# A 1-core decoder-layer kernel: smaller first loads and a new order of transposes and blocks at the start, and other PSUM banks and a split last tile at the out/FFN transition

## The edit

At the front, x is loaded as columns 0 to 511, 512 to 1023 and 1024 to 2047 for each half of the tokens, and the first two slabs as halves between them; parameters of the state-space branch and the constants are asked for later. The first slabs are rounded and subtracted in parts. The order of transposes, matmul blocks and roundings is changed, three `warm` calls stand where six did, and the third slab is rounded before the last four pairs of `xT` are made. VectorE's set-up work of the state-space branch starts six slabs later, and that of ScalarE four. At the transition, the last tile for t = 1 gets its last two slabs in two column halves, the second half in bank 0; all eight banks take turned rows, so all transposes of t = 0 stand before those of t = 1; the early FFN blocks use banks 2 and 3.

```diff
 
...
         early_hi, early_lo, early_used = sem("early_hi"), sem("early_lo"), sem("early_used")
         h_shift, normed_act = sem("h_shift"), sem("normed_act")
...
         in_ident, in_cst, in_ssm, in_small, in_rows, in_gb = sem("in_ident"), sem("in_cst"), sem("in_ssm"), sem("in_small"), sem("in_rows"), sem("in_gb")
         out_stored = sem("out_stored")
...
             "lnrow_hi", "lnrow_lo", "split_done", "s_ready", "s_psum", "s_copied", "diag_ready", "x_psum", "out_act"))
...
-            def load_x(n):
-                t, cut = n % 2, slice(n // 2 * SLAB, n // 2 * SLAB + SLAB)
-                sy.dma_start(xrow[:, t, cut], x_v[:, t, cut]).then_inc(in_x[n], 16)
+            def load_x(n, c0, c1):
+                t = n % 2
+                sy.dma_start(xrow[:, t, c0:c1], x_v[:, t, c0:c1]).then_inc(in_x[n], 16)
+
+            def load_half(n, s, h, done):
+                cut = slice(h * 512, h * 512 + 512)
+                sy.dma_start(raw[:, s:s + 1, cut], slabs[n:n + 1, :, cut].rearrange("a p n -> p a n")).then_inc(done, 16)
 
             def first_slab(n, s):
                 sy.dma_start(raw[:, s:s + 1, :], slabs[n:n + 1].rearrange("a p n -> p a n")
@@ -333,27 +341,34 @@
             def front_load(v):
                 load(v - FRONT0, v % RING, lo_dve, v - (RING - 1))
             sy.dma_start(cst[:, 0:P], consts[:, 0:P]).then_inc(in_ident, 16)
-            load_x(0)
-            load_x(1)
-            first_slab(0, 2)
-            first_slab(2, 3)
-            load_x(2)
-            load_x(3)
+            for t in range(2):
+                load_x(t, 0, 512)
+            load_half(0, 2, 0, first_raw)
+            for t in range(2):
+                load_x(2 + t, 512, 1024)
+            load_half(0, 2, 1, raw_ready[2])
+            load_half(2, 3, 0, second_raw)
+            load_half(2, 3, 1, raw_ready[3])
+            for t in range(2):
+                load_x(4 + t, 1024, D)
             for s in range(2):
                 sy.sem_inc(raw_ready[s], 16)
                 first_slab(1 + 2 * s, s)
+            front_load(6)
+            front_load(7)
             sy.dma_start(sp[:, 0:3, :], ssm).then_inc(in_ssm, 16)
+            front_load(8)
             sy.dma_start(cst[:, P:C_N], consts[:, P:C_N]).then_inc(in_cst, 16)
-            front_load(6)
-            sy.dma_start(bpar[:], ssm_b).then_inc(in_small, 16)
-            front_load(7)
-            sy.dma_start(cP[:], ssm_c).then_inc(in_small, 16)
-            front_load(8)
-            sy.dma_start(col[:], cols).then_inc(in_small, 16)
-            sy.dma_start(posi[:], pos.to_broadcast([P, TOK])).then_inc(in_small, 16)
             front_load(9)
             for n in range(8):
                 front_load(10 + n)
+                if n == 0:
+                    sy.dma_start(bpar[:], ssm_b).then_inc(in_small, 16)
+                if n == 1:
+                    sy.dma_start(col[:], cols).then_inc(in_small, 16)
+                    sy.dma_start(posi[:], pos.to_broadcast([P, TOK])).then_inc(in_small, 16)
+                if n == 2:
+                    sy.dma_start(cP[:], ssm_c).then_inc(in_small, 16)
...
                     ac.wait_ge(slab_used, v - (RING - 1))
-                first = FRONT0 if isinstance(i, int) and i == 0 and start + k == FRONT0 else 0
-                nc.scalar.activation(whi[:, s, :], raw[:, s, :], ACT.Copy).then_inc(hi_ready, 1 + empty + first)
-
+                nc.scalar.activation(whi[:, s, :], raw[:, s, :], ACT.Copy).then_inc(hi_ready, 1 + empty)
+            def round_part(s, c0, c1):
+                return nc.scalar.activation(whi[:, s, c0:c1], raw[:, s, c0:c1], ACT.Copy)
+
+            def first_high(n):
+
+                if n == 0:
+                    ac.wait_ge(first_raw, 16)
+                    round_part(2, 0, 512).then_inc(first_hi, 1)
+                elif n == 1:
+                    ac.wait_ge(raw_ready[2], 16)
+                    round_part(2, 512, 768).then_inc(first_hi, 1)
+                else:
+                    round_part(2, 768, 1024).then_inc(hi_ready, 1 + FRONT0)
+
+            def second_high(n):
+
+                if n == 0:
+                    ac.wait_ge(second_raw, 16)
+                    round_part(3, 0, 512).then_inc(second_hi, 1)
+                else:
+                    ac.wait_ge(raw_ready[3], 16)
+                    round_part(3, 512, 1024).then_inc(hi_ready, 1)
 
             for k in range(8):
                 ac.wait_ge(xt_psum, k + 1)
                 nc.scalar.activation(xT[:, 2 * k:2 * k + 2, 0, :],
                                      ps[:, 2 + k % 6, :].rearrange("p (a t) -> p a t", a=2), ACT.Copy).then_inc(xt_hi, 1)
-                if k in (1, 3):
-                    high(0, FRONT0, FRONT_PER, k // 2)
-            for k in (2, 3):
-                high(0, FRONT0, FRONT_PER, k)
-
-            ac.wait_ge(in_ssm, 16)
-            ac.wait_ge(in_cst, 16)
-            nc.scalar.activation(sp[:, 2, :], sp[:, 2, :], ACT.Exp).then_inc(ssm_exp, 1)
+                if k in (1, 2, 3):
+                    first_high(k - 1)
+                if k == 3:
+                    second_high(0)
+                    second_high(1)
+                    high(0, FRONT0, FRONT_PER, 2)
+            high(0, FRONT0, FRONT_PER, 3)
...
-            high(0, FRONT0, FRONT_PER, RING)
-            high(0, FRONT0, FRONT_PER, RING + 1)
-            front_copy(0, 0, 0)
+            for e in range(2):
+                high(0, FRONT0, FRONT_PER, RING + 2 * e)
+                high(0, FRONT0, FRONT_PER, RING + 2 * e + 1)
+                front_copy(0, e, e)
+
+            ac.wait_ge(in_ssm, 16)
+            ac.wait_ge(in_cst, 16)
+            nc.scalar.activation(sp[:, 2, :], sp[:, 2, :], ACT.Exp).then_inc(ssm_exp, 1)
+            high(1, FRONT0, FRONT_PER, RING)
+            high(1, FRONT0, FRONT_PER, RING + 1)
+            front_copy(1, 0, 2)
 
             ac.wait_ge(ssm_phase, 1)
             nc.scalar.activation(sp[:, 3, :], sp[:, 3, :], ACT.Exp).then_inc(ssm_exp, 1)
-            high(0, FRONT0, FRONT_PER, RING + 2)
+            high(1, FRONT0, FRONT_PER, RING + 2)
             ac.wait_ge(ssm_phase, 2)
             nc.scalar.activation(sp[:, 5, :], theta[:, 0:PAIRS], ACT.Sin, scale=TWO_PI).then_inc(ssm_trig, 1)
...
-            high(0, FRONT0, FRONT_PER, RING + 3)
-            front_copy(0, 1, 1)
-
-            with ac.Fori(1, 4) as i:
+            high(1, FRONT0, FRONT_PER, RING + 3)
+            front_copy(1, 1, 3)
+
+
+            with ac.Fori(2, 4) as i:
...
-                nc.scalar.activation(tmp[:, k % 4, :], ps[:, 2 + (k // 2) % 6, (k % 2) * TOK:(k % 2 + 1) * TOK], ACT.Identity,
+                nc.scalar.activation(tmp[:, k % 4, :], ps[:, H_BANK[k // 2], (k % 2) * TOK:(k % 2 + 1) * TOK], ACT.Identity,
...
-                    nc.scalar.activation(tmp[:, 1, :], ps[:, 4 if first and e == 1 else 0, 0:TOK], ACT.Silu).then_inc(ffn_silu, 1)
+                    nc.scalar.activation(tmp[:, 1, :], ps[:, (2 + 2 * e) if first else 0, 0:TOK], ACT.Silu).then_inc(ffn_silu, 1)
...
             def turn_x(k, t):
-                pe.wait_ge(in_x[k // 4 * 2 + t], 16)
+                pe.wait_ge(in_x[min(k // 2, 2) * 2 + t], 16)
...
-            for t in range(2):
-                for k in range(4):
-                    turn_x(k, t)
-            warm(6)
+            for k0 in (0, 2):
+                for t in range(2):
+                    for k in (k0, k0 + 1):
+                        turn_x(k, t)
+                if k0 == 0:
+                    warm(3)
 
 
             pe.wait_ge(xt_lo, 2)
+            def turn_pairs(k0):
+                for k in (k0, k0 + 1):
+                    for t in range(2):
+                        turn_x(k, t)
+
+            pe.wait_ge(first_lo, 1)
+            fold_tile(0, 2, 0, xT, range(0, 4), True, False)
+            pe.wait_ge(xt_lo, 3)
+            pe.wait_ge(first_lo, 2)
+            fold_tile(0, 2, 4, xT, range(4, 6), False, False)
+            pe.wait_ge(xt_lo, 4)
             pe.wait_ge(lo_dve, FRONT0 + 1)
-            fold_tile(0, FRONT0, 0, xT, range(0, 4), True, False)
-            for k in (4, 5):
-                for t in range(2):
-                    turn_x(k, t)
-            pe.wait_ge(xt_lo, 4)
-            fold_tile(0, FRONT0, 4, xT, range(4, 8), False, False).then_inc(slab_used, 1 + FRONT0)
-            for k in (6, 7):
-                for t in range(2):
-                    turn_x(k, t)
+            fold_tile(0, 2, 6, xT, range(6, 8), False, False).then_inc(slab_used, 1 + FRONT0)
+            pe.wait_ge(second_lo, 1)
+            fold_tile(1, 3, 0, xT, range(0, 4), True, False)
+            turn_pairs(4)
             pe.wait_ge(lo_dve, FRONT0 + 2)
-            fold_tile(1, FRONT0 + 1, 0, xT, range(0, 8), True, False).then_inc(slab_used, 1)
+            fold_tile(1, 3, 4, xT, range(4, 8), False, False).then_inc(slab_used, 1)
+            turn_pairs(6)
+            pe.wait_ge(xt_lo, 6)
+            pe.wait_ge(lo_dve, FRONT0 + 3)
```

(184 more changed lines are left out.)

## What the kernel has to compute

```python
z = h @ w_in[l]
u_ssm, c_q, c_kv, k_rope_raw, gate_logits = jnp.split(z, split_at, axis=-1)
...
mix = (g_ssm * ssm_out + g_mla * mla_out) @ w_out[l]
h = layer_norm(DEEPNORM_ALPHA * h + mix, ln1_g[l], ln1_b[l])

ffn = (jax.nn.silu(h @ w_ffn_gate[l]) * (h @ w_ffn_up[l])) @ w_ffn_down[l]
h = layer_norm(DEEPNORM_ALPHA * h + ffn, ln2_g[l], ln2_b[l])
```

## Baseline

| | |
|---|---|
| median of 3 runs | 1328.84 us (1328.02 to 1329.03) |
| the profiled execution | 1328.52 us |
| its span in the trace | 1326.3 us |
| TensorE matmul (PE) busy | 1315.8 us, 99% |
| TensorE weight load (PEld) busy | 1241.9 us, 94% |
| VectorE (DVE) busy | 836.4 us, 63% |
| ScalarE (ACT) busy | 649.2 us, 49% |
| granted TensorE clock, mean | 1.0 |
| HBM read | 248.08 MB, 189 GB/s over the span |

### Profiler output for the unedited kernel

How to read it: one execution, slowest core, us unless ns; L and a number is a source line. 1 busy time by engine, 2 the same in 40 slices (tenths; PEclk the granted TensorE clock), 3 DMA queues, 4 the chain that set the end, 5 groups by cost and what they waited for, 6 DMA issues and landing times.

```text
span 1326.3 us, 28044 instructions
## 1 busy us (share of the span) xinstructions
PE 1315.8 (99%) x10944; PEld 1241.9 (94%) x10944; DVE 836.4 (63%) x1232; ACT 649.2 (49%) x910; POOL 23.0 (2%) x50
## 2 busy tenths in 40 slices
PE   9999999999999999999999999999999999999998
PEld 8999999999999998879999999999999998888886
DVE  6787868687785776477565655555555546545545
ACT  5566557474656544365444444444444453334332
POOL 0022000000010000000000000000000000000000
PEclk9999999999999999999999999999999999999999
DMA  8656455445466776744666666666666676656563
GB/s 288 206 189 193 145 173 161 159 141 179 146 168 203 259 231 203 248 161 152 198 190 192 192 196 195 190 190 194 195 196 190 206 238 196 197 178 206 176 210 106
DMA packets 79773, 253.19 MB, mean 191 GB/s; under 512 B 16544, under 2 KB 17504, under 8 KB 79584
## 3 DMA queue, kind: packets, MB, share of 16 engines
q1 hardware_dynamic: 78160, 251.43, 60.1%
q0 software_dynamic: 1408, 0.63, 0.2%
q10 hardware_dynamic: 144, 0.26, 0.1%
HBM read 248.08 MB, written 2.10 MB: 189 GB/s over the span
## 4 chain that ended last, share of the span: by engine, by line
PE 97%; DVE 1%; ACT 1%; DMA 0%; issue 0%; SPq 0%; DVEq 0%; ACTq 0%
PE ps L895 22%; PE ps L897 22%; PE ps L896 22%; PE ps L907 9%; PE ps L908 9%; PE ps L909 9%; PE ps L1093 1%; PE ps L1140 1%; PE ps L1089 1%; DMA xrow<-x 0%; PE ps L1034 0%; DVE wlo L475 0%; PE ps L1075 0%; PE ps L1048 0%; PE ps L1056 0%; PE ps L1141 0%
## 5 line engine op out<-in xcount | busy, mean ns | idle before, releaser
L475 DVE TENSOR_TENSOR wlo<-raw,whi 128x1024 fp32r<-128x1024 f32 x450 | 546.8, 1223 | 335.2 <-ACT whi L519 333.0
L519 ACT ACTIVATE whi<-raw 128x1024 fp32r<-128x1024 f32 x450 | 477.0, 1062 | 523.9 <-PE ps L897 317.8
L896 PE MATMUL ps<-hT,whi 128*128 128x256 f32 x1376 | 378.4, 275 | 0.0
L897 PE MATMUL ps<-hT,wlo 128*128 128x256 f32 x1376 | 378.4, 275 | 0.0
L895 PE MATMUL ps<-hT,whi 128*128 128x256 f32 x1376 | 378.4, 275 | 0.0
L896 PEld LDWEIGHTS ps<-hT,whi 128*128 128x128 f32 x1376 | 258.3, 188 | 0.0
L897 PEld LDWEIGHTS ps<-hT,wlo 128*128 128x128 f32 x1376 | 258.3, 188 | 0.0
L895 PEld LDWEIGHTS ps<-hT,whi 128*128 128x128 f32 x1376 | 258.3, 188 | 0.0
L895 PE MATMUL ps<-xT,whi 128*128 128x256 f32 x784 | 220.6, 281 | 0.7 <-DVE wlo L475 0.6
L897 PE MATMUL ps<-xT,wlo 128*128 128x256 f32 x784 | 216.4, 276 | 0.0
L896 PE MATMUL ps<-xT,whi 128*128 128x256 f32 x784 | 216.2, 276 | 0.0
(11 more groups left out here) (275 smaller groups left out, 1483.0 us busy)
## 6 DMA issues: line engine op xcount, KB each, us to landing
raw<-slabs SPq DMA_DIRECT2D x450, 512.0 KB, 3.6
xrow<-x SPq DMA_DIRECT2D x4, 512.0 KB, 6.9
rows<-x SPq DMA_DIRECT2D x4, 512.0 KB, 6.5
gb<-ln_rows SPq DMA_DIRECT2D x4, 512.0 KB, 7.6
eraw<-slabs SPq DMA_DIRECT2D x4, 512.0 KB, 6.9
gb<-ln_rows SPq DMA_DIRECT2D x1, 2048.0 KB, 7.7
out<-rows SPq DMA_DIRECT2D x7, 256.0 KB, 2.6
yb<-u SPq DMA_DIRECT2D x32, 24.0 KB, 3.2
```

Of the source, the lines that this page charges most:

```text
L475: unit.tensor_tensor(wlo[:, s, :], raw[:, s, :], whi[:, s, :].bitcast(F32), ALU.subtract).then_inc(done, 1 + empty_after)
L519: nc.scalar.activation(whi[:, s, :], raw[:, s, :], ACT.Copy).then_inc(hi_ready, 1 + empty + first)
L896: mm(ps[:, bank, 0:TOK], hi, src[:, kt, 1, :], start=False, stop=False)
L897: ins = mm(ps[:, bank, 0:TOK], lo, src[:, kt, 0, :], start=False, stop=(last and n == len(kts) - 1))
```

## Measured

The kernel needs nearly the same time, 0.19% less.

| | before | after |
|---|---|---|
| median, side by side | 1328.64 us (21 runs) | 1326.35 us (21 runs) |
| the profiled execution | 1328.52 us | 1326.99 us |
| its span | 1326.3 us | 1324.8 us |

The ratio is 0.9981, with a 95% interval of 0.9975 to 0.9988: the change made the kernel 2.5 us faster by the ratio and 2.3 us by the medians, where 1326.8 us was forecast. The profiled execution of after lies 0.6 us over its median, so its trace shows 1.5 us of gain.

The account below looks back on a forecast made before the run. TensorE was taken to bound the kernel, busy for 1315.8 of 1326.3 us. About 1.0 us at the front and 1.1 less 0.1 us at the transition sum to 2.0 us, giving 1326.8 us, range 1325.2 to 1328.5.

Parts of the forecast that it names:

- the forecast 2.0 us: Whole kernel: the summed gain of about 1.0 us at the front and 1.1 less 0.1 us at the transition.
- The head start of 2.0 us at the front: Front: smaller pieces of x and half a slab let the first real block start at 9.4 us, not 11.36.
- The loss of 1.0 us behind it: Front: TensorE waits 1.0 us for the last `xT` pairs behind the third slab's rounding and subtraction, leaving about 1.0 us gain.
- The transition's 1.0 us: Output projection to FFN: first FFN block 1.1 us sooner, less 0.1 us for the 12 extra matmuls.

## Looking back

### Why the prediction was right

**The main cause.** TensorE, busy for 99% of the span, gets real work sooner at two places. With the changes at the front alone the kernel took 1326.85 us against 1328.78, with those at the transition alone 1327.56, and with both 1326.15 beside them (1326.35 against 1328.64 in the first measurement). The two parts make 1.9 and 1.2 us by their medians and 2.3 to 2.6 together; each of these differences is uncertain by about 1.2 us, so they add up within what was measured. But what added up to the forecast 2.0 us was not all what the forecast had named: in the two traces of the changed kernel TensorE's lead at its last matmul was 1.0 and 1.3 us, and 0.5 us more came behind that matmul. Both executions were 0.5 to 0.6 us longer than their medians. That the total came so near is in part luck.

**The head start of 2.0 us at the front held.** The first x block starts at 9.44 us in the profiled run instead of 11.36, and at 9.04 to 9.95 in four more traces with the same front. It needs the first 512 columns of x and half a slab only: the first eight transposes, which serve both halves of the tokens, start at 5.65 us, where those of the second half had started at 7.37. With x in whole pieces again the first block started at 10.49 us, so that the smaller pieces of x make more than half of the head start. 512 KB pieces of x had a median of 6.9 us from issue to landing, 256 KB ones 4.8. The Trainium skill's "SBUF — State Buffer", in its section on the DMA setup-cost knee, says that every transfer pays a roughly fixed cost that does not grow with its bytes, so that half the bytes do not come in half the time. The two medians fit that, but they do not isolate it, as both hold time spent behind other loads in the queue.

**The loss of 1.0 us behind it was right in cause and near in size.** The third slab landed at 15.00 us (14.5 forecast), its rounding and subtraction stood ahead of the last four `xT` pairs, and TensorE, done with its other work at 17.7 us (17.2 forecast), waited 0.87 us for them. The lead that stayed behind the first four slabs was 0.56 us in the profiled run and 0.78 to 1.38 in the four others; the mean of the five is 1.0, the forecast value. It does not follow the head start but the landing of the third slab: rounding of it began at 15.00, 14.81, 14.36, 14.24 and 14.19 us, and the leads, in the same order, were 0.56, 0.78, 1.03, 1.32 and 1.38 us.

**The transition's 1.0 us was forecast a little too large.** TensorE gained 0.82 to 0.85 us over it in every trace with the whole change at this place. The first FFN block started 1.56 us sooner, more than the 1.1 forecast, but the next one waited 0.30 us for `hT`, and the lead that lasted was 1.0 us less the 0.15 that the 12 extra matmuls cost (0.1 forecast). With the last tile in one piece again the gain was 0.48 us: the split of the tile gives about 0.36 us, by ending the statistics about half a microsecond sooner, and the eight banks, the order of the transposes and the smaller normalised pieces give the rest.

**What the prediction left out is the way from 25 us to the end.** It took the front's gain to the end undiminished. In the profiled run all of it was gone at 91.15 us: TensorE waited 0.63 us for the low part of a slab that stood on VectorE behind a reciprocal of 1.75 us and two products, and the same matmul had started at 91.15 us before the change. The chain behind it starts at a slab that landed at 79.38 us (79.39 before): ScalarE rounds it ahead of the roots that the reciprocals read. Four other traces kept 0.61 to 1.74 us past this point, and in the three of them with VectorE's order unchanged it was, to 0.01 us, as much as that slab was sooner; the one with x in whole pieces lost 0.67 of 0.69 us. With the low part moved ahead of the reciprocal, the wait was gone, the lead grew from 1.38 to 1.74 us over the stretch, and the median was 1325.40 us against 1326.15.

Why that landing had not moved can be followed back, but was not tested. VectorE's subtractions free the room for the loads, and VectorE was ahead by only 0.19 us at 63 us in the profiled run, and by 0.18 with x in whole pieces, where four other traces had passed on all but 0.07 or 0.08 us of TensorE's lead. In these two, VectorE had last waited at 53.17 and 51.95 us, for slabs whose own landing ScalarE had waited for; in the other four at 57.3 to 57.9 us, for slabs that ScalarE rounded as soon as TensorE let it. Before the change VectorE had 3.19 us to spare at 63 us; the set-up work of the state-space branch, placed six slabs later, fills that time. No run put it back alone, so its share is argued and not shown.

**What stays open.** The sum of 2.0 us stands against the measured 2.3 to 2.6. In the profiled run the lead at the last matmul was 1.0 us, and 0.5 more came behind it: from the start of the last matmul to the end of the span there were 5.29 us before the change and 4.70 to 4.77 in all seven other traces, with the front's part alone and the transition's part alone too. The last store issues on SyncE's queue ended at 1323.14 us, 2.1 us behind that matmul, in the kernel before, where the last but one took 0.96 us, and at 1321.71, 1.65 us behind it, in the changed one, where each took 0.34. The rows, before

```profile
1318.35 4.79 SPq L456 DMA_DIRECT2D out<-rows  x6
```

and after:

```profile
1318.12 3.59 SPq L471 DMA_DIRECT2D out<-rows  x5
```

There is one trace of the kernel before, so whether the slow issue is its habit or that run's chance can't be said. Two things speak for a habit without showing it: the profiled execution of the kernel before (1328.52 us) was no longer than its medians (1328.64 and 1328.78), and the 1.9 and 1.2 us of the two parts come to the 2.6 us of both together if each part holds the same 0.5 us. Nor was it tried what makes the first slabs land sooner in one run than in another.

### What to carry to other kernels

A kernel whose busiest engine has no idle time left still has the stretch before its first useful work: cut the first loads to what the first operation needs, and order the helpers by that. Then follow the lead, by the start of the same instruction in both traces, to the end: it passes on only where no other engine's chain (here a slab's landing, a root and a reciprocal ahead of the operand that the busy engine needs) was as late as that engine itself. Judge a gain of 0.2% by medians of many runs, since one trace may be one in which it was lost.

### What was not expected of the hardware

The same kernel started its first x block at 9.44 us in one run and at 9.95 in another, and the third slab, behind about 3 MB of other loads, landed between 14.2 and 15.0 us in five runs of one front. The lead behind the first four slabs scattered with it from 0.56 to 1.38 us, a spread nearly as large as the front's mean gain of 1.0 us.
